# One attention stage, nine tiles: the order of the query tiles and of their masks

## The chip, the cores and the metric

The kernel runs on one NeuronCore of a Trainium2 chip (trn2). The time is the device time of one execution in microseconds (us). Engines are named as in the profile: PE is TensorE's matmuls, PEld its weight loads, DVE VectorE, ACT ScalarE, POOL GpSimd, SP the queue that issues most DMAs.

## The reference, cut to what matters

Two trunk layers of a streaming encoder for 1024 prompt tokens and 32 sample tokens. The change touches the first layer's attention alone, which is sparse: an indexer scores all keys, each query keeps the best 256 (40 for the sample), and only those enter a softmax with a distance penalty.

```python
score = where(admissible, sum_h relu(qi . ki) * wi, -inf)
_, sel = top_k(score, n_sel)
logits = q . k[sel] / 8 - slope * abs(q_pos - sel)     # 16 heads, 4 key heads
out = softmax(logits) @ v[sel]
```

A query sees keys up to the end of its chunk of 64, so a tile of 128 queries at place t sees at most 128 * (t + 1) keys.

## The kernel before, in words

**Stages.** The kernel is a chain of phases with barriers between them: index projection, `mixer_a` (the first attention), `out_norm` (output projection), a feed-forward phase, and the same for the second layer. `mixer_a` first computes the scores, then finds each query's threshold in 31 rounds of bisection while PE does the projections, and then runs the loop that the change touches. That loop ends the phase; its matmuls are plain fp32.

**The attention loop.** There are nine query tiles: 0 to 7 of 128 prompt tokens each, and `SAMPLE` (number 8) of 32. Each takes eight steps `g`, so `STEPS` is 72; a step does two heads (m = 0 and 1) of one tile. Before, the tile is `g // 8`: 0, 1, ... 7, sample. Every engine runs the same loop over g, in software pipeline:

- PE in step g: transposes two pieces of the probabilities of step g-2 (`turn_over`, L628), multiplies queries by keys for step g (`logits`, L613), then multiplies values and transposed probabilities of step g-2 (`multiply`, L647), with its further transposes between; in every second step it also transposes a finished output (`turn_outputs`, L656).
- DVE in step g: scales a finished output (every second step, L986 and L988), copies odd transposed pieces of g-2 (L979), reads the two heads' logits of g out of PSUM while adding the mask and taking the row's extreme (`read_logits`, L965), and then does two pieces of mask work.
- ACT: exponentials (L731), even transposed pieces (L744, L740, L741), outputs (L753).

`logits(g)` waits until DVE has read both heads of g-1 (`s_read`), because they share PSUM banks. `multiply(g, 1)` waits for DVE's copy. PE, DVE and ACT take their work strictly in the written order.

**The masks.** `masking(t)` turns the scores of tile t (2 to 7) into the mask with the distance in it. It is a generator of seven pieces, all on DVE over 128 * (t + 1) columns: L910, L914, L918 with L919, a scan L924, L928, L933, L938. `mask_sample` (L948 to L957) has six pieces, `settle` (L883 to L899, thresholds of tiles 6 and 7) four. Tiles 0 and 1 need none. Before the change, the step that opens a tile t runs out what is left of the running generator, and then starts the mask of tile t + 2 (with `settle` chained behind the mask of tile 4). `islice(later, 2)` takes two pieces after the reads of each step. A mask of seven pieces is thus spread over the first four of a tile's eight steps, and the last four have none:

```python
if g % 8 == 0 and g < STEPS:
    t = g // 8
    for _ in later: pass
    if t + 2 <= SAMPLE:
        later = itertools.chain(masking(t + 2) if t + 2 < QT else mask_sample(), settle() if t == 2 else ())
...
    read_logits(g, 1)
    for _ in itertools.islice(later, 2): pass
```

**After the loop.** All compute engines pass a barrier, and `out_norm` starts with ACT's and DVE's split of the first output tile (L1687, L1732), then PE (L1673).

Of the kernel before, what the change touches and what calls it, by code (L numbers as in the profile page):

```python
# [21 lines left out]
QT = SEQ // P  # L22
SAMPLE = QT
# [362 lines left out]
def mixer_a(c):  # L386
# [55 lines left out]
    ON_ACT = (6, 7)  # L442
    ON_DVE = (2, 3, 4, 5)
    NA, ND = len(ON_ACT), len(ON_DVE)
    ranked = list(range(2, QT))
    slope = lambda c2, m, h: 2.0 ** (-(4 * (2 * c2 + m) + h + 1) / 2)
    STEPS = 9 * 8

    def score(t):
# [6 lines left out]
    def height(t):  # L456
        return P if t < QT else NEW
# [21 lines left out]

    def heads(g):  # L480

        t, p = divmod(g, 8)
        c2, j, i = p // 4, p // 2 % 2, p % 2
        return t, c2, j, i

    def groups(t):
        b = first_blocks(t)
        return [b[j:j + 4] for j in range(0, len(b), 4)]

    def turns(g):  # L490

        gs = groups(g // 8)
        return [(m, j) for m in (0, 1) for j in range(len(gs))]

    turns_before, act_before, dve_before = [0], [0], [0]
    for g in range(STEPS):
        n = len(turns(g))
# [60 lines left out]
    def tensor(pe):  # L558
# [58 lines left out]
                        mm.then_inc(s_logit, 1)  # L617

        def turn_over(g, k):
            t, n = g // 8, height(g // 8)  # L620
            m, j = turns(g)[k]
            seq = turns_before[g] + k
            pe.wait_ge(s_exp, 2 * g + m + 1)
            if seq >= 2:
                pe.wait_ge(s_pv, seq - 1)
            for x, blk in enumerate(groups(t)[j]):
                key, size = P * (4 * j + x), NEW if blk == VNEW else P
                mm = nc.tensor.transpose(bank(c, 4 + k % 2)[0:size, P * x:P * x + n], prob[0:n, g % 3, m, key:key + size],  # L628
                                         c.ident[0:n, 0:n])
            mm.then_inc(s_tr, 1)  # L630
# [18 lines left out]
            mm.then_inc(s_pv, 1)  # L649

        def turn_outputs(grp):
            t = grp // 4
            n = height(t)
            pe.wait_ge(s_norm, grp + 1)
            for m in (0, 1):
                mm = nc.tensor.transpose(bank(c, 6 + grp % 2)[:, P * m:P * m + n],  # L656
                                         o_nat[0:n, grp % 2, m].rearrange("p i d -> p (i d)"), c.ident[0:n, 0:n])
            mm.then_inc(s_ot, 1)
# [10 lines left out]
        for g in range(STEPS + 3):  # L669
            n = len(turns(g - 2)) if 2 <= g < STEPS + 2 else 0  # L670
# [11 lines left out]
    def scalar(act):  # L682
# [42 lines left out]
                rows(*ROWS_AFTER[sub])  # L725

        def exps(g, m):
            t = g // 8
            L, n, sl = keys_of(t), height(t), g % 3
            act.wait_ge(s_read, 2 * g + m + 1)  # L730
            nc.scalar.activation(prob[0:n, sl, m, 0:L], prob[0:n, sl, m, 0:L], ACT.Exp,  # L731
                                 bias=lowest[0:n, 2 * sl + m:2 * sl + m + 1], scale=-1.0).then_inc(s_exp, 1)

        def copy_turned(g, k):
            t = g // 8
            m, j = turns(g)[k]
            act.wait_ge(s_tr, turns_before[g] + k + 1)
            b = bank(c, 4 + k % 2).rearrange("p (x q) -> p x q", x=4)
            if t == SAMPLE:
                nc.scalar.activation(pt[:, k, 0, 0:NEW], b[:, 0, 0:NEW], ACT.Copy)  # L740
                nc.scalar.activation(pt[0:NEW, k, 1, 0:NEW], b[0:NEW, 1, 0:NEW], ACT.Copy).then_inc(s_cpa, 1)  # L741
            else:
                e = len(groups(t)[j])
                nc.scalar.activation(pt[:, k, 0:e, :], b[:, 0:e], ACT.Copy).then_inc(s_cpa, 1)  # L744

        def take_output(grp):
            t = grp // 4
            c2, j = grp // 2 % 2, grp % 2
            n = height(t)
            act.wait_ge(s_ot, grp + 1)  # L750
            src = bank(c, 6 + grp % 2, 2 * P).rearrange("p (m q) -> p m q", m=2)[:, :, 0:n]
            dst = c.o_col[:, 4 * c2:4 * c2 + 4, P * t:P * t + n].rearrange("p (m j) q -> p m j q", j=2)[:, :, j]
            nc.scalar.activation(dst, src, ACT.Copy).then_inc(s_oe, 1)  # L753

        for x, (t, ch, part) in enumerate(cells):
            n, size = height(t), cell_keys(x)[0]
# [24 lines left out]
        for g in range(STEPS + 3):  # L781
            n = len(turns(g - 2)) if 2 <= g < STEPS + 2 else 0
# [11 lines left out]
    def vector(v):  # L794
# [108 lines left out]
        def masking(t):  # L903

            L, j = keys_of(t), t - 2
            y = score(t)
            tied, order = tie[:, 0:L], rank[:, 0:L]
            nonlocal masks
            v.wait_ge(s_mask, masks)
            nc.vector.tensor_scalar(y, y, level[:, j:j + 1], sign[:, j:j + 1], ALU.subtract, ALU.mult).then_inc(s_mask, 1)  # L910
            masks += 1
            yield
            v.wait_ge(s_mask, masks)
            nc.vector.tensor_scalar(tied, y, 0.0, 0.0, ALU.is_gt, ALU.add, accum_out=count[:, j:j + 1]).then_inc(s_mask, 1)  # L914
            masks += 1
            yield
            v.wait_ge(s_mask, masks)
            nc.vector.tensor_scalar(tied, y, 0.0, None, ALU.is_equal).then_inc(s_mask, 1)  # L918
            nc.vector.tensor_scalar(count[:, j:j + 1], count[:, j:j + 1], -1.0, float(TOPK), ALU.mult,  # L919
                                    ALU.add).then_inc(s_mask, 1)  # L920
            masks += 2
            yield
            v.wait_ge(s_mask, masks)
            nc.vector.tensor_tensor_scan(order, tied, tied, 0.0, ALU.add, ALU.max).then_inc(s_mask, 1)  # L924
            masks += 1
            yield
            v.wait_ge(s_mask, masks)
            nc.vector.scalar_tensor_tensor(out=tied, in0=order, scalar=count[:, j:j + 1], in1=tied, op0=ALU.is_gt,  # L928
                                           op1=ALU.mult).then_inc(s_mask, 1)
            masks += 1  # L930
            yield
            v.wait_ge(s_mask, masks)
            nc.vector.scalar_tensor_tensor(out=tied, in0=y, scalar=0.0, in1=tied, op0=ALU.is_lt,  # L933
                                           op1=ALU.add).then_inc(s_mask, 1)
            masks += 1
            yield
            v.wait_ge(s_mask, masks)
            nc.vector.scalar_tensor_tensor(out=y, in0=tied, scalar=BIG, in1=dist_of(t), op0=ALU.mult,  # L938
                                           op1=ALU.add).then_inc(s_mask, 1)
            masks += 1  # L940
            yield
# [25 lines left out]
                                           lowest[0:n, 2 * sl + m:2 * sl + m + 1]).then_inc(s_read, 1)  # L967

        def copy_turned(g, k):
            t = g // 8  # L970
            m, j = turns(g)[k]
            v.wait_ge(s_tr, turns_before[g] + k + 1)
            b = bank(c, 4 + k % 2).rearrange("p (x q) -> p x q", x=4)
            if t == SAMPLE:
                nc.vector.tensor_copy(pt[:, k, 0, 0:NEW], b[:, 0, 0:NEW])
                nc.vector.tensor_copy(pt[0:NEW, k, 1, 0:NEW], b[0:NEW, 1, 0:NEW]).then_inc(s_cpv, 1)
            else:
                e = len(groups(t)[j])
                nc.vector.tensor_copy(pt[:, k, 0:e, :], b[:, 0:e]).then_inc(s_cpv, 1)  # L979

        def scale_outputs(grp):
            n = height(grp // 4)
            v.wait_ge(s_pv, turns_before[2 * grp + 2])
            o = bank(c, 6 + grp % 2, 260)[0:n].rearrange("p (x d) -> p x d", x=4)
            inv = inverse[0:n, 4 * (grp % 2):4 * (grp % 2) + 4].rearrange("p (x a) -> p x a", a=1)
            nc.vector.reciprocal(inv, o[:, :, 64:65]).then_inc(s_inv, 1)  # L986
            v.wait_ge(s_inv, grp + 1)
            nc.vector.tensor_tensor(o_nat[0:n, grp % 2].rearrange("p m i d -> p (m i) d"), o[:, :, 0:64],  # L988
                                    inv.to_broadcast([n, 4, 64]), ALU.mult).then_inc(s_norm, 1)

        later = ()
        for g in range(STEPS + 3):
            if g % 8 == 0 and g < STEPS:
                t = g // 8
                for _ in later:
                    pass
                if t + 2 <= SAMPLE:
                    later = itertools.chain(masking(t + 2) if t + 2 < QT else mask_sample(), settle() if t == 2 else ())
                if t >= 2:
                    v.wait_ge(s_mask, masks)  # L1000
            n = len(turns(g - 2)) if 2 <= g < STEPS + 2 else 0
            if g >= 4 and g % 2 == 0:
                scale_outputs((g - 4) // 2)
            if n:
                copy_turned(g - 2, 1)
            if g < STEPS:
                read_logits(g, 0)
            if n > 2:
                copy_turned(g - 2, 3)
            if g < STEPS:  # L1010
                read_logits(g, 1)
                for _ in itertools.islice(later, 2):
                    pass
# [1528 lines left out]
```

## Time and profile before

| | us |
|---|---|
| median of 3 runs (lowest to highest) | 3237.25 (3233.51 to 3244.14) |
| the profiled execution, its own time | 3240.52 |
| its span in the trace | 3238.7 |
| PE busy | 3097.0 (96% of the span) |
| DVE busy | 1527.9 (47%) |
| ACT busy | 885.6 (27%) |
| mean granted TensorE clock | 0.972 of full |
| the attention loop in the trace | from 289.98 to 645.92 |

The profiled execution's own time is 1.8 us above its span, and 3.3 us above the median of the three runs. Its mean granted clock is near full speed; the attention loop holds most of what is missing. "Granted clock" 1.00 is 2.4 GHz, 0.50 is 1.2 GHz.

### The profile page before, as it was taken

Reading aid. Unit: us, or ns where it says so; the run is one execution under the profiler, and the core shown is the slowest. Engines: PE = TensorE matmul, PEld = TensorE weight load, DVE = VectorE, ACT = ScalarE, POOL = GpSimd, SP = SyncE. Lnnn points to the kernel's source line nnn. Section 1 sums busy time; section 2 is a strip of 40 time slices with the busy share of each in tenths; the row PEclk is TensorE's granted clock in tenths of the full one; section 3 lists DMA queues with packets and bytes.
Section 4 is the critical chain, followed back from the end, with each engine's and each line's share of the span. In section 5 each row is a group of like instructions: output and inputs, shape, how many; then the busy total and the mean of one; then the engine's idle time right before and its main releaser. Section 6 shows DMA issues by size and latency. Waiting matters only on the chain.

```text
span 3238.7 us, 49137 instructions
## 1 busy us (share of the span) xinstructions
PE 3097.0 (96%) x19621; PEld 2896.2 (89%) x19621; DVE 1527.9 (47%) x2914; ACT 885.6 (27%) x1915; POOL 1020.5 (32%) x495
## 2 busy tenths in 40 slices
PE   8799999999999999999989999988999999999996
PEld 8498777778999999999988999977899999999996
DVE  1897765444533334333464455565454333343335
ACT  2475444443011110011133454453300111100112
POOL 2132000045543333343232221213444433333432
PEclk9898899899999999999999999999999999999998
DMA  2121000012211111111012111111222111111101
GB/s 86 30 63 47 1 1 1 2 71 71 88 53 52 45 45 45 39 52 45 12 64 63 43 49 49 37 40 66 69 84 59 42 53 47 46 45 39 52 0 54
DMA packets 209372, 149.75 MB, mean 46 GB/s; under 512 B 28914, under 2 KB 195764, under 8 KB 209236
## 3 DMA queue, kind: packets, MB, share of 16 engines
q1 hardware_dynamic: 209236, 147.85, 15.3%
q8 instruction: 96, 1.57, 0.2%
q14 instruction: 40, 0.33, 0.0%
HBM read 128.09 MB, written 19.73 MB: 46 GB/s over the span
## 4 chain that ended last, share of the span: by engine, by line
PE 91%; DVE 4%; ACT 2%; issue 1%; POOL 1%; DMA 1%; SPq 0%; POOLq 0%; ACTq 0%; DVEq 0%
PE psum L153 48%; PE psum L2069 16%; PE psum L1673 6%; PE psum L647 5%; PE psum L582 4%; PE psum L613 3%; PE psum L628 2%; PE psum L1261 2%; PE psum L1235 2%; PE psum L1249 1%; PE psum L568 1%; DVE bias L814 1%; PE psum L1210 0%; PE psum L1627 0%; PE psum L1872 0%
## 5 line engine op out<-in xcount | busy, mean ns | idle before, releaser
L153 PE MATMUL psum<-x_hi,w_hi 128*128 128x352 f32 (+1 forms) x3192 | 1041.5, 326 | 25.4 <-DVE gate L2306 15.4
L153 PE MATMUL psum<-x_hi,w_lo 128*128 128x352 f32 (+1 forms) x3192 | 1028.4, 322 | 0.0
L153 PE MATMUL psum<-x_lo,w_hi 128*128 128x352 f32 (+1 forms) x3192 | 1028.2, 322 | 0.0
L122 POOL TENSOR_TENSOR w_hi<-w_raw,zeros 128x1024 fp32r<-128x1024 f32 (+1 forms) x209 | 381.9, 1827 | 1527.3 <-PE psum L153 953.0
L153 PEld LDWEIGHTS psum<-x_hi,w_hi 128*128 128x128 f32 (+1 forms) x3192 | 602.0, 189 | 28.2 <-issue 27.3
L153 PEld LDWEIGHTS psum<-x_lo,w_hi 128*128 128x128 f32 (+1 forms) x3192 | 602.9, 189 | 0.5
L153 PEld LDWEIGHTS psum<-x_hi,w_lo 128*128 128x128 f32 (+1 forms) x3192 | 601.6, 188 | 0.5
L124 POOL TENSOR_TENSOR w_lo<-w_raw,w_hi 128x1024 fp32r<-128x1024 f32 (+1 forms) x209 | 490.2, 2346 | 16.4
L2322 DVE TENSOR_TENSOR gate<-psum,gate 128x352 f32<-128x352 f32 x120 | 63.0, 525 | 749.4 <-PE psum L153 749.4
L2069 PE MATMUL psum<-h_hi,w_hi 128*128 128x352 f32 x1056 | 340.8, 323 | 1.2 <-DVE h_lo L2344 1.0
L2069 PE MATMUL psum<-h_lo,w_hi 128*128 128x352 f32 x1056 | 338.3, 320 | 0.0
L2069 PE MATMUL psum<-h_hi,w_lo 128*128 128x352 f32 x1056 | 338.1, 320 | 0.0
L2293 DVE TENSOR_TENSOR o_col<-psum,o_col 128x352 f32<-128x352 f32 x528 | 263.3, 520 | 157.3 <-PE psum L2069 155.1
L2069 PEld LDWEIGHTS psum<-h_hi,w_hi 128*128 128x128 f32 x1056 | 198.0, 188 | 1.9 <-issue 1.6
L2069 PEld LDWEIGHTS psum<-h_lo,w_hi 128*128 128x128 f32 x1056 | 198.4, 188 | 0.0
L2069 PEld LDWEIGHTS psum<-h_hi,w_lo 128*128 128x128 f32 x1056 | 197.9, 187 | 0.0
L2326 DVE TENSOR_TENSOR h_lo<-gate,h_hi 128x352 fp32r<-128x352 f32 x120 | 197.3, 1670 | 0.0
L647 PEld LDWEIGHTS psum<-valsA,ptA 128*128 128x128 f32 (+1 forms) x1216 | 153.9, 198 | 42.9 <-issue 24.9
L647 PE MATMUL psum<-valsA,ptA 128*128 128x65 f32 (+1 forms) x1216 | 173.1, 288 | 3.6 <-DVE ptA L979 2.7
L2222 ACT ACTIVATE h_hi<-gate 128x352 fp32r<-128x352 f32 x120 | 59.8, 498 | 426.9 <-DVE gate L2322 426.9
L2219 ACT ACT_TABLE_LOAD x20 | 25.7, 1283 | 491.8 <-PE psum L153 491.8
L1446 DVE CUSTOM_DVE_ANT_0 probB<-psum,distB 128x128 f32<-128x128 f32 (+5 forms) x144 | 96.4, 707 | 122.7 <-PE psum L1235 121.8
(461 smaller groups left out, 4113.5 us busy)
## 6 DMA issues: line engine op xcount, KB each, us to landing
w_raw<-in_ffn_w_dram SPq DMA_DIRECT2D x132, 512.0 KB
w_raw<-in_b_w_in_dram SPq DMA_DIRECT2D x24, 512.0 KB
w_raw<-in_ple_w_gate_dram SPq DMA_DIRECT2D x16, 512.0 KB
x_nat<-in_x_prompt_dram SPq DMA_DIRECT2D x8, 512.0 KB, 8.2
w_raw<-in_a_w_in_dram SPq DMA_DIRECT2D x8, 512.0 KB
w_raw<-in_a_w_in_dram SPq DMA_DIRECT2D x16, 256.0 KB
x_rows<-x_rows SPq DMA_DIRECT2D x8, 512.0 KB, 2.6
out_new_b_v_prompt_dram<-valsB SPq DMA_DIRECT2D x8, 512.0 KB, 3.3
```

The costliest lines, as they stand in the source:

```text
L122: nc.gpsimd.tensor_tensor(c.w_hi[s][:, 0:kc], c.w_raw[s][:, 0:kc], zero, ALU.add).then_inc(c.split[s], 1)
L124: nc.gpsimd.tensor_tensor(c.w_lo[s][:, 0:kc], c.w_raw[s][:, 0:kc], c.w_hi[s][:, 0:kc].bitcast(F32), ALU.subtract).then_inc(c.split[s], 1)
L153: last = c.nc.tensor.matmul(out, w, x, start=(n == 0), stop=(n == 3 * len(terms) - 1))
L582: mm = nc.tensor.matmul(o, x[s][:, k, :], y[:, k, piece(t)], start=(j == 0), stop=(j == 23))
L613: mm = nc.tensor.matmul(c.psum[0:n, 1024 * m + a:1024 * m + a + size], queries[rows, 4 * c2 + 2 * i + j, q:q + n], keys[rows, c2, key:key ...
L628: mm = nc.tensor.transpose(bank(c, 4 + k % 2)[0:size, P * x:P * x + n], prob[0:n, g % 3, m, key:key + size], c.ident[0:n, 0:n])
L647: mm = nc.tensor.matmul(c.psum[0:n, at:at + 65], pt[0:size, k, x, 0:n], vals[0:size, blk, 2 * c2 + m, :], start=(j == 0 and x == 0), stop= ...
L1446: nc.vector.tensor_tensor_reduce(prob[:, sl, m, 0:L], c.psum[:, 1024 * m:1024 * m + L], dist[:, o:o + L], slope(h), -LOWEST, ALU.add, ALU.min,
L1673: mm = nc.tensor.matmul(out, o[t % 2][:, u, 0:n], ww[:, cols], start=(j == 0 and x == 0), stop=(j == KC - 1 and x == 2))
L2069: mm = nc.tensor.matmul(o, w[s][:, m, :], h[:, j, piece(t)], start=(j == 0 and k == 0), stop=(j == 1 and k == 2))
L2293: nc.vector.tensor_tensor(o, src, o, ALU.add).then_inc(s_da, 1)
L2326: nc.vector.tensor_tensor(h_lo[:, j, piece(done)], gate[:, 1, piece(done)], h_hi[:, j, piece(done)].bitcast(F32), ALU.subtract).then_inc(s ...
```

## The change

The order of the tiles becomes a table, and everything that took `g // 8` as the tile looks it up. The masks are built by one generator over all tiles, in the order of the table, and it no longer stops at a tile's end: two pieces follow each step's reads until all are made. A step that opens a tile makes what is missing of that tile's mask first. No instruction's shape and no count changes.

```diff
+    TILES = (1, 2, 0, 3, SAMPLE, 4, 5, 6, 7)
     def heads(g):
-        t, p = divmod(g, 8)
-        c2, j, i = p // 4, p // 2 % 2, p % 2
-        return t, c2, j, i
+        p = g % 8
+        return TILES[g // 8], p // 4, p // 2 % 2, p % 2
...
-            t = g // 8
+            t = TILES[g // 8]
...
-        later = ()
+        made = {0, 1}
+        def all_masks():
+            settled = False
+            for t in TILES:
+                if t < 2:
+                    continue
+                if t in ON_ACT and not settled:
+                    settled = True
+                    yield from settle()
+                yield from mask_sample() if t == SAMPLE else masking(t)
+                made.add(t)
+        later = all_masks()
         for g in range(STEPS + 3):
             if g % 8 == 0 and g < STEPS:
-                t = g // 8
-                for _ in later:
-                    pass
-                if t + 2 <= SAMPLE:
-                    later = itertools.chain(masking(t + 2) if t + 2 < QT else mask_sample(), settle() if t == 2 else ())
+                t = TILES[g // 8]
+                while t not in made:
+                    next(later, None)
                 if t >= 2:
                     v.wait_ge(s_mask, masks)
```

`ON_ACT` is (6, 7). The line `t = TILES[g // 8]` stands for the same edit in `turns`, `turn_over`, `turn_outputs`, `exps`, `copy_turned` (ACT and DVE), `take_output` and `scale_outputs`.

## Rows read from the trace of the kernel before

**Rows 1.** The page: engine shares of the chain that ended last.
```profile
PE 91%; DVE 4%; ACT 2%; issue 1%; POOL 1%; DMA 1%; SPq 0%; POOLq 0%; ACTq 0%; DVEq 0%
```

**Rows 2.** Windows, one per tile: length, busy time by engine, clock, DMA.
```profile
core 0: us, PE busy (x) PEld busy (x) DVE busy (x) ACT busy (x) POOL busy (x), PEclk, DMA share, GB/s
289.98:308.91 18.93, 16.58 (x75) 11.98 (x75) 12.00 (x53) 7.62 (x25) 3.75 (x2) 0.55 0.09 29
308.91:339.74 30.83, 30.83 (x128) 22.59 (x127) 16.23 (x58) 11.46 (x29) 0.00 (x0) 0.50 0.00 1
339.74:367.98 28.24, 27.19 (x175) 19.89 (x174) 22.46 (x66) 13.82 (x29) 0.00 (x0) 0.88 0.00 1
367.98:399.33 31.35, 30.91 (x223) 23.37 (x222) 23.85 (x58) 16.69 (x29) 0.00 (x0) 1.00 0.00 1
399.33:442.35 43.02, 40.82 (x298) 32.19 (x297) 26.82 (x64) 21.16 (x34) 0.00 (x0) 1.00 0.00 1
...
548.86:613.17 64.31, 61.92 (x447) 48.53 (x446) 31.90 (x57) 27.68 (x37) 0.00 (x0) 1.00 0.00 1
613.17:645.92 32.75, 30.83 (x261) 23.18 (x260) 11.88 (x62) 12.27 (x43) 0.00 (x0) 0.75 0.01 1
```

**Rows 3.** Windows of two steps each: tiles 0, 1, 2 twice, 3.
```profile
303.91:308.91 5.00, 5.00 (x24) 3.79 (x23) 2.17 (x13) 2.21 (x8) 0.00 (x0) 0.50 0.01 3
327.59:335.83 8.24, 8.24 (x36) 6.18 (x35) 3.01 (x12) 2.96 (x9) 0.00 (x0) 0.50 0.01 2
339.74:347.90 8.16, 8.16 (x38) 5.48 (x37) 4.89 (x16) 3.19 (x8) 0.00 (x0) 0.59 0.00 0
361.77:367.98 6.21, 6.21 (x47) 4.76 (x46) 4.00 (x13) 3.55 (x8) 0.00 (x0) 1.00 0.00 0
391.38:399.33 7.95, 7.95 (x59) 6.10 (x58) 4.32 (x12) 4.24 (x8) 0.00 (x0) 1.00 0.01 2
```

**Rows 4.** Timeline of DVE in tile 2, a packed stretch's ends: start, length.
```profile
349.18 0.16 DVE L986 RECIPROCAL inverseA<-psum 128x4 f32<-128x4 f32 x1
...
352.78 0.55 DVE L979 COPY ptA<-psum 128x384 f32<-128x384 f32 x1
```

**Rows 5.** Groups of DVE, 341 to 490 us: the mask work of tiles 4 to 7.
```profile
L924 DVE TENSOR_TENSOR_SCAN rankA<-tieA 128x640 int16<-128x640 bf16 (+3 forms) x4 | 7.6, 1891 | 0.1
...
L928 DVE SCALAR_TENSOR_TENSOR tieA<-rankA,countA,tieA 128x640 bf16<-128x640 int16 (+3 forms) x4 | 4.3, 1081 | 0.0
L933 DVE SCALAR_TENSOR_TENSOR tieA<-bias,tieA 128x640 bf16<-128x640 f32 (+3 forms) x4 | 4.1, 1024 | 0.1
L938 DVE SCALAR_TENSOR_TENSOR bias<-tieA,dist 128x640 f32<-128x640 bf16 (+3 forms) x4 | 4.1, 1021 | 0.0
L914 DVE TENSOR_SCALAR_CACHE_REDUCE tieA<-bias 128x640 bf16<-128x640 f32 (+3 forms) x4 | 4.1, 1020 | 0.1
L910 DVE TENSOR_SCALAR bias<-bias,levelA,signA 128x640 f32<-128x640 f32 (+3 forms) x4 | 2.8, 710 | 0.0
...
L890 DVE TENSOR_SCALAR_CACHE_REDUCE tieA<-bias,aboveA 128x896 bf16<-128x896 f32 (+1 forms) x2 | 2.4, 1210 | 0.0
L918 DVE TENSOR_SCALAR tieA<-bias 128x640 bf16<-128x640 f32 (+3 forms) x4 | 2.4, 589 | 0.0
```

**Rows 6.** Timeline of DVE in the loop's first steps.
```profile
292.52 1.50 DVE L918 TENSOR_SCALAR tieA<-bias 128x384 bf16<-128x384 f32 x1
```

**Rows 7.** Windows at two changes of the granted clock.
```profile
291.50:292.00 0.50, 0.50 (x6) 0.32 (x4) 0.47 (x2) 0.21 (x1) 0.50 (x1) 0.74 0.00 0
346.00:346.50 0.50, 0.50 (x5) 0.42 (x3) 0.28 (x1) 0.00 (x0) 0.00 (x0) 0.65 0.00 0
```

**Rows 8.** Timeline of PE: logits of tile 7, of the sample's third and last steps.
```profile
605.05 1.99 PE L613 MATMUL psum<-keysA,o_col 64*128 64x512 f32 x8
...
626.10 0.47 PE L613 MATMUL psum<-keysA,o_col 64*32 64x128 f32 x8
...
637.92 0.74 PE L613 MATMUL psum<-keysA,o_col 64*32 64x128 f32 x8
```

More of the change, by code:

```diff
@@ L490, in turns @@
     def turns(g):
-        gs = groups(g // 8)
+        gs = groups(TILES[g // 8])
         return [(m, j) for m in (0, 1) for j in range(len(gs))]
@@ L619, in turn_over @@
         def turn_over(g, k):
-            t, n = g // 8, height(g // 8)
+            t = TILES[g // 8]
+            n = height(t)
             m, j = turns(g)[k]
@@ L651, in turn_outputs @@
         def turn_outputs(grp):
-            t = grp // 4
+            t = TILES[grp // 4]
             n = height(t)
@@ L734, in copy_turned @@
         def copy_turned(g, k):
-            t = g // 8
+            t = TILES[g // 8]
             m, j = turns(g)[k]
@@ L746, in take_output @@
         def take_output(grp):
-            t = grp // 4
+            t = TILES[grp // 4]
             c2, j = grp // 2 % 2, grp % 2
@@ L969, in copy_turned @@
         def copy_turned(g, k):
-            t = g // 8
+            t = TILES[g // 8]
             m, j = turns(g)[k]
@@ L981, in scale_outputs @@
         def scale_outputs(grp):
-            n = height(grp // 4)
+            n = height(TILES[grp // 4])
             v.wait_ge(s_pv, turns_before[2 * grp + 2])
@@ L989, in scale_outputs @@
                                     inv.to_broadcast([n, 4, 64]), ALU.mult).then_inc(s_norm, 1)
-        later = ()
+        made = {0, 1}
[10 more added lines that the diff above has]
+        later = all_masks()
         for g in range(STEPS + 3):
             if g % 8 == 0 and g < STEPS:
-                t = g // 8
-                for _ in later:
-                    pass
-                if t + 2 <= SAMPLE:
-                    later = itertools.chain(masking(t + 2) if t + 2 < QT else mask_sample(), settle() if t == 2 else ())
+                t = TILES[g // 8]
+                while t not in made:
+                    next(later, None)
                 if t >= 2:
```

## The prediction

> **What bounds the kernel now.** I read the page first: the chain that ended last is PE for 91% of the span [rows 1], so an edit counts where it makes PE wait, do more, or run at another clock. The change touches one stage, so next come windows over the attention loop, cut where the first logits matmul (L613) of each tile starts [rows 2]. Two things show. From tile 4 on PE is busy nearly throughout at clock 1.00, and DVE has room: 26.8 of 43.0 us in tile 4, 31.9 of 64.3 in tile 7. In the small tiles it is otherwise. Tiles 0 and 1 run at clock 0.50 (1.2 GHz), and in tiles 2 and 3 DVE is busy 22.5 of 28.2 and 23.9 of 31.4 us: with the masks it is nearly as full as PE.
>
> Then two steps of each small tile, free of mask work or almost [rows 3]: a step is 2.50 us in tile 0, 4.12 in tile 1 (both at the half clock), 3.10 in tile 2 and 3.97 in tile 3 (full clock). Last, where the clock changes [rows 7]: it falls at about 291.7, when the pipeline is still filling and PE has had gaps between short logits; it rises at about 346.3, in the second step of tile 2, whose logits are 384 columns wide, although PE was busy without a gap through all 30.83 us of tile 1. In the last window, the sample's, its mean is 0.75 [rows 2], so it falls again there, under the sample's short matmuls.
>
> **The change part by part.** Nothing is removed or added: PE's matmuls, DVE's pieces and ACT's are the same. What moves is (a) who is neighbour to whom, hence the clock and the pipeline's fill and drain, and (b) the time at which DVE makes the masks. No DMA is issued in the loop's order, POOL does nothing in it past its start, and the one new kind of wait, `s_mask` at a tile's opening, is on DVE's own finished work: cost nil.
>
> *The masks' places.* With two pieces a step and no pause, 52 pieces take steps 0 to 25. Steps 0 to 7 (tile 1) take those of tiles 2 and 3 and two of the sample; steps 8 and 9 the rest of the sample's; steps 10 to 25 all of tiles 4 to 7 and `settle`. Before, tiles 6 and 7's masks ran while tiles 4 and 5 were computed, where DVE had room. Now they fall into the slots of tile 0 and early tile 3. So in steps 10 to 25 I add up DVE, which works in order:
> - Mask pieces: the rows shown sum to 7.6 + 4.3 + 4.1 + 4.1 + 4.1 + 2.8 + 2.4 + 2.4 = 31.8 us [rows 5], the tiny ones (counts, accumulator reads, the rest of `settle`) about 1.8 more. Packed, an instruction starts some 0.05 us before the recorded end of the one before, over some 36 of them: 31.9.
> - The steady part of a step. In tile 2, 349.18 to 352.78 held one step and two pieces of tile 4 [rows 4]; less those (0.88 + 0.82, overlapping: 1.58) and counting the output's scaling half, 1.75 is left. The same step busy time by windows is 2.00 [rows 3], unpacked; in tile 0 1.08, packed 0.96. By step: 10 to 15 (tile 2) 6 x 1.75 = 10.5; 16 and 17 (reads of tile 0, copies of tile 2) 2 x 1.2; 18 to 23 6 x 0.96 = 5.8; 24 and 25 (reads of tile 3, copies of tile 0) 2 x 1.75. Sum 22.2.
> - Together 54.1 us for sixteen steps, 3.4 a step. PE alone would need 3.1 in tile 2, 2.7 in steps 16 and 17 (its logits narrower), 2.5 in tile 0 even at the half clock, and 3.7 in steps 24 and 25 at it (2.5, with 2.0 us of 512-column logits in place of 0.8): 46.4. DVE is late, so PE's odd-piece product waits for DVE's copy, and each step is DVE's. I take 54.1; bounds are 46.4 (all hidden) and 58 (unpacked).
>
> *The front, from the loop's start to the last own step of tile 3.* Before: 18.93 + 30.83 + 28.24 + 31.35 = 109.35 us [rows 2]. After:
> - Steps 0 to 7, tile 1 first. In tile 0 the first three steps took 18.93 - 5 x 2.50 = 6.4 us, half of it a DVE queue with one 1.50 us piece ahead of the first copy [rows 6]. With 256 columns reads and logits are each some 0.3 to 0.4 longer: 7.7. I take the clock as falling all the same. Five steps at 4.12: 20.6. Sum 28.3. DVE needs 1.5 plus at most 1.9 here: hidden under PE at the half clock.
> - Steps 8 and 9 as the first two of tile 2 before: 8.2 [rows 3], with the rise in the second.
> - Steps 10 to 25: 54.1. Tile 0's low load lets the clock fall, but DVE's queue hides that.
> - Steps 26 to 31 of tile 3: 6 x 3.97 = 23.8. The clock has to rise again under 512-column logits; I take 0.9 for a late rise (between nothing and one cold half step, 2.0).
>
> 115.3, so +5.9 us.
>
> *The back.* Before, tile 4, tile 7 and the sample with drain: 43.02 + 64.31 + 32.75 = 140.1. After:
> - The sample behind tile 3: two steps with tile 3's products, 3.97 less the wide logits, plus the sample's: 3.4 each; six of its own at (637.92 - 626.10) / 5 = 2.4 [rows 8]: 21.0.
> - Tile 4: its first two steps hold the sample's products and start at the half clock. Before they held tile 3's, 2.9 each (3.97 less the 1.0 of half the 1.99 for 1024 columns [rows 8]); the sample's are 1.7. That is -2.4, and half a cold first window, in which logits of 640 columns and products double, gives +1.8. 43.02 - 0.6 = 42.4.
> - Tiles 5 and 6 keep their neighbours.
> - Tile 7 ends the loop. A step is 8.2 ((64.31 + 1.5) / 8: two of the eight held tile 6's products, an eighth less of some 6.2 each). Up to its last logits 56.1; then that step, 8.2; two steps with no logits, whose first transposed piece is then waited for (+0.4 each): 8.2 - 2.0 + 0.4 = 6.6 and 5.6; output, about 1.6 (a DVE scaling, a transpose, a copy). Sum 78.1.
>
> 141.5, so +1.4 us. The barrier up to `out_norm`'s first matmul stays; before, PE came into it at half clock, now at full, and I expect it to fall in the gap all the same: nil, bounds -2.1 and +2.
>
> **Sum:** +5.9 + 1.4 = +7.3, 0.23%. The profiled execution would be 3240.5 + 7.3 = 3247.8; it stands 3.3 above the median of the runs, so the median would be 3237.25 + 7.3 = 3244.6, say 3245. What a measurement of this kernel can tell from no change is about 0.3%, 9.7 us, so my likeliest case is "no difference to tell", on the slow side.
>
> **The rivals.**
> 1. *Slower by over 0.3%: the clock falls while tile 2's products still run.* In steps 10 to 17 DVE stretches PE's steps from 3.1 to about 3.5 us, 4.4 in step 15 (scan of tile 5). PE's two falls before came in gaps and under short matmuls [rows 7, 2]. If it falls before step 16, PE's tile-2 steps (2.7 warm) cost up to 5.4, above DVE's 2.9: +2.5 for each. From 2.4 us of this on (one such step) the time is over the bound; with two, +12.3, 3249.5. Against it: once up in tile 2 the clock stayed up, with PE waiting for some 1 us of 28 [rows 2]. Late rises in tiles 3 and 4 act in the same direction. Chance 0.33.
> 2. *The masks are hidden anyway:* 46.4 in place of 54.1, so -0.4, 3237. For it: with 22.5 us of DVE in tile 2 PE was still busy 27.2 of 28.2 [rows 2]. Against it: packed DVE work is simply longer than the steps. 0.12.
> 3. *The clock is not lost at the start.* Tile 1's logits are twice as wide as tile 0's. Held at 1.00, steps 3 to 9 would be DVE's, 2.8 to 3.1 us: about -10, net -3, 3234. Against it: the fall at 291.7 came when only two logits had run, and the gaps stay. 0.08. The Trainium skill, "TensorE: Matmul & The Clock Gate", Part 1, says that sustained matmul activity releases the throttle. By that rule tile 1 would rise in its second step, and this rival would hold; the trace disagrees, since 30.83 us of gapless work stayed at 0.50 [rows 2]. Its Part 4 says that transposes do not count as such activity, which would fit, and no run here shows it.
> 4. *Faster by over 0.3%* needs rivals 2 and 3 together: 0.04.
>
> My own case holds 0.43. **Range:** rival 3 below with 3234, the first rival's two cold steps plus unpacked DVE (+4) and late rises above, 3256: 3234 to 3256. Faster 0.04, within 0.3% 0.59, slower 0.37.
>
> **What the profile would show.** Right: in steps 10 to 25 DVE busy nearly without a break and PE waiting on L979 and L965, some 54 us; tile 0's slot about 23 us where it was 18.9; tile 1 at 0.50; three rises (tiles 2, 3 and 4). No mask piece after tile 3's second step. Wrong: a clock of 1.00 in tile 1, a clock of 0.50 with PE busy throughout in steps 16 and 17, or DVE with idle time before L979 there. If the whole loop is shorter than its 356 us of before, a term of the sum is mis-sized, tile 0's slot first.

## The result: 12 us slower, and the profile after

The changed kernel takes 3253.76 us (median of 7 runs, 3249.03 to 3260.02); the kernel before took 3240.14 in 7 runs beside it. The ratio is 1.0038 with a 95% interval of 1.0023 to 1.0054, that is +12.3 us (+7.5 to +17.5); this figure, and not the 13.6 between the two medians, is used from here on. No change lies outside the interval; the 0.3% (9.7 us) that the prediction took as its bound lies inside it. The profiled execution took 3250.73 us with a span of 3249.0, 10.3 above the span of before. Of these, 2.8 lie ahead of the loop, in work that the change doesn't touch (the first L613 starts at 292.80 instead of 289.98); after the loop nothing is added (its first L1685 starts at 659.68, before's L1673 stood at 649.27). So the loop itself is 7.4 us longer in this pair of executions. Line numbers in rows of the changed kernel and of the experiments are a little higher from the mask code on (the copy L979 of before is L980 in the changed kernel).

The windows by tile, in the order of the run (tiles 1, 2, 0, 3, sample, 4, then 7 up to its last step, then that step and the drain); columns as in [rows 2]:

```profile
core 0: us, PE busy (x) PEld busy (x) DVE busy (x) ACT busy (x) POOL busy (x), PEclk, DMA share, GB/s
292.80:318.77 25.97, 22.73 (x113) 15.91 (x113) 20.31 (x63) 9.92 (x24) 3.75 (x2) 0.67 0.07 21
318.77:344.56 25.79, 24.68 (x175) 18.27 (x174) 25.17 (x78) 13.65 (x29) 0.00 (x0) 1.00 0.00 1
344.56:370.34 25.78, 22.86 (x109) 17.61 (x108) 23.96 (x72) 9.59 (x30) 0.00 (x0) 0.59 0.00 1
370.34:405.88 35.54, 33.40 (x204) 23.52 (x203) 24.46 (x58) 15.82 (x29) 0.00 (x0) 0.87 0.01 1
405.88:425.34 19.46, 19.46 (x189) 14.72 (x188) 9.17 (x54) 9.69 (x35) 0.00 (x0) 0.80 0.01 1
425.34:471.48 46.14, 43.95 (x279) 31.75 (x278) 19.03 (x57) 20.07 (x37) 0.00 (x0) 0.86 0.01 1
577.99:634.18 56.19, 54.10 (x390) 42.41 (x389) 27.53 (x49) 24.40 (x33) 0.00 (x0) 1.00 0.00 1
634.18:656.10 21.92, 19.61 (x149) 16.63 (x148) 7.74 (x14) 6.89 (x11) 0.00 (x0) 1.00 0.00 1
```

Read beside [rows 2]. Tile 0 is the cheapest tile, and its slot (third row) takes 25.8 us where it took 18.9, fill included. DVE is busy 24.0 of these 25.8, and 25.2 of 25.8 in tile 2's: these are the slots in which work queues up on it. The clock column tells the rest: 0.67 in tile 1, since it rose inside that tile (at 311.7), where before it stayed at 0.50; 0.59 in tile 0's slot; 0.87 and 0.86 in tiles 3 and 4, which had 1.00 in the kernel before. The middle of the run is where it was lost.

Where DVE's queue meets PE, in the timeline of the changed kernel's steps 16 and 17 (start, length, engine and line; the bracket is idle time and who ended it):

```profile
345.42 1.02 DVE L929 SCALAR_TENSOR_TENSOR tieA<-rankA,countA,tieA 128x768 bf16<-128x768 int16 x1
346.36 0.18 DVE L987 RECIPROCAL inverseA<-psum 128x4 f32<-128x4 f32 x1
346.91 0.55 DVE L980 COPY ptA<-psum 128x384 f32<-128x384 f32 x1
347.51 0.88 PE L648 MATMUL psum<-valsA,ptA 128*128 128x65 f32 x6 [1.64 <-DVE ptA L980]
...
349.93 2.82 PE L648 MATMUL psum<-valsA,ptA 128*128 128x65 f32 x12
```

PE stands still for 1.64 us for a copy of 0.55 us, since DVE has a scan and L929 of tile 5's mask ahead of it. This step still runs at clock 1.00. The clock falls at 349.2, where step 17 begins: four logits of 128 columns take 0.80 us there, and took 0.49 at 344.56. Half-microsecond windows just behind this fall, at the rise, and just behind the second fall (clock: third figure from the end):

```profile
349.50:350.00 0.50, 0.50 (x5) 0.28 (x3) 0.50 (x2) 0.26 (x1) 0.00 (x0) 0.50 0.00 0
376.50:377.00 0.50, 0.30 (x2) 0.16 (x2) 0.50 (x1) 0.00 (x0) 0.00 (x0) 0.99 0.00 0
383.50:384.00 0.50, 0.50 (x4) 0.50 (x3) 0.01 (x1) 0.24 (x2) 0.00 (x0) 0.50 0.00 0
```

The second fall, at 383.3, comes behind a wait of the same kind, for the last mask pieces of tile 7:

```profile
379.92 1.22 DVE L939 SCALAR_TENSOR_TENSOR bias<-tieA,dist 128x1024 f32<-128x1024 bf16 x1
...
382.35 1.11 PE L648 MATMUL psum<-valsA,ptA 128*128 128x65 f32 x8 [1.35 <-DVE ptA L980]
...
385.52 1.72 PE L613 MATMUL psum<-keysA,o_col 64*128 64x512 f32 x4
```

A third stretch at 1.2 GHz lies over the end of the sample and the first steps of tile 4 (from 417.5 to 437.9, in tile 4's third step). The logits of tile 4's third step, 2.51 us where tile 4 at full clock has 1.35:

```profile
434.96 2.51 PE L613 MATMUL psum<-keysA,o_col 64*128 64x512 f32 x8
...
442.41 1.35 PE L613 MATMUL psum<-keysA,o_col 64*128 64x512 f32 x8
```

### The profile page after: what moved, and what is told of

Same layout as the page of the kernel before. It is cut to its first block, busy times and chain, and to the rows that moved or that the text cites. A ratio compares the mean times of both kernels' runs of the same rounds, so it can differ in the third digit from the quotient of the medians.

```text
span 3249.0 us, 49137 instructions
## 1 busy us (share of the span) xinstructions
PE 3101.9 (95%) x19621; PEld 2898.0 (89%) x19621; DVE 1529.4 (47%) x2914; ACT 885.3 (27%) x1915; POOL 1020.1 (31%) x495
## 4 chain that ended last, share of the span: by engine, by line
PE 90%; DVE 5%; ACT 2%; issue 1%; POOL 1%; DMA 1%; SPq 0%; POOLq 0%; ACTq 0%; DVEq 0%
PE psum L153 48%; PE psum L2081 16%; PE psum L1685 6%; PE psum L648 4%; PE psum L582 4%; PE psum L613 2%; PE psum L1273 2%; PE psum L629 2%; PE psum L1247 2%; PE psum L1261 1%; PE psum L568 1%; DVE bias L815 1%; PE psum L1222 0%; PE psum L1639 0%; DVE probA L966 0%
## 5 line engine op out<-in xcount | busy, mean ns | idle before, releaser
L153 PEld LDWEIGHTS psum<-x_hi,w_hi 128*128 128x128 f32 (+1 forms) x3192 | 602.3, 189 | 28.1 <-issue 27.3
```

The source lines that it names most:

```text
L153: last = c.nc.tensor.matmul(out, w, x, start=(n == 0), stop=(n == 3 * len(terms) - 1))
```

## The experiments

Twelve kernels, each timed in five rounds; a difference in us is (ratio - 1) x 3240, with its interval. "Against before" is meant where nothing else is said.

### Parting the change: masks, sample, front

The change has three parts: the masks' pace, the sample in the middle, and the front order 1, 2, 0, 3. To put masks where I want them, the generator is replaced by a table of places:

```diff
+        PLACES = {0: (2, 3), 1: (4, "settle"), 3: (5, SAMPLE), 5: (6,), 6: (7,)}
+        running = []
+        def mask_of(x):
+            yield from settle() if x == "settle" else mask_sample() if x == SAMPLE else masking(x)
+            made.add(x)
+        def pieces(n):
+            while n and running:
+                try:
+                    next(running[0])
+                    n -= 1
+                except StopIteration:
+                    running.pop(0)
...
+                running.extend(mask_of(x) for x in PLACES.get(g // 8, ()))
...
-                for _ in itertools.islice(later, 2):
-                    pass
+                pieces(2)
```

**Masks only.** Edit to the changed kernel: `TILES = (0, 1, 2, 3, 4, 5, 6, 7, SAMPLE)`, generator as changed.

> Old tile order (0 to 7, sample), but the masks built without pause, as in the change. My theory (DVE's queue binds where mask pieces fall into small tiles): tiles 0 and 1 run at the half clock, their steps of 2.5 and 4.1 us hide two pieces each, so only tile 2 (steps 16 to 23), which now carries the masks of tiles 6 and 7, some 16 us, is bound by DVE: 8 x 1.75 + 16 = 30 us where it took 28.2. Loop +2 to +4 us against before. Rival (the early masks are the whole loss): +10 us or more, and the order costs nothing. Rival (the order is the whole loss): 0.

Measured: 3243.07 us, ratio 1.0013 (1.0001 to 1.0026), +4.2 us (+0.3 to +8.4). Tile 2's slot, the one with the masks of tiles 6 and 7:

```profile
337.27:372.90 35.63, 30.83 (x175) 22.57 (x174) 31.93 (x76) 13.76 (x29) 0.00 (x0) 0.81 0.00 0
```

35.6 us against 28.2 [rows 2], with DVE busy 31.9. The mechanism and the median are as expected; the slot is 7.4 us longer where I had 1.8, and the clock falls in it as well (0.81). Part of this the execution made up by a rise within tile 1 (at 329.9, before at 346.3): tiles 0 to 2 together took 82.3 us, before 78.0. Neither rival holds, that of no cost only just (+0.3): the pace costs, but not the whole 12 us.

**Order only.** The changed order with the table above.

> The changed tile order, but each mask is built while the same tile is computed as before the change (2 and 3 with tile 1, 4 and settle with tile 2, 5 and the sample's with tile 3, 6 with tile 4, 7 with tile 5). My theory: the DVE waits of tile 0's and tile 3's slots go, 5 to 8 us less than the changed kernel; what is left against before is the seam from the sample to tile 4 at the half clock, +3 to +5 us. Rival (the masks are the whole loss): equal to before. Rival (the order is the whole loss): equal to the changed kernel, +13.

Measured: 3238.37 us, ratio 1.0000 (0.9985 to 1.0015). By the median the rival "equal to before" holds, and my +3 to +5 is at the edge of the interval; the kernel is 12.3 us under the changed one, where I had 5 to 8. The windows of tiles 2, 0 and 3 say more:

```profile
317.15:342.59 25.44, 24.14 (x176) 18.06 (x175) 22.52 (x67) 13.80 (x29) 0.00 (x0) 1.00 0.00 1
342.59:356.69 14.10, 14.06 (x110) 11.29 (x109) 8.63 (x49) 9.42 (x29) 0.00 (x0) 1.00 0.00 1
356.69:387.63 30.94, 28.98 (x203) 21.25 (x203) 27.03 (x75) 15.87 (x29) 0.00 (x0) 1.00 0.01 1
```

Without mask pieces, tile 0 in the third place takes 14.1 us, not 25.8, at clock 1.00. PE is busy 14.06 of 14.10: a step of tile 0 is 1.5 us, and the clock doesn't fall. That was nowhere in my prediction, which had 2.5 us a step "even at the half clock".

**Sample only.** Order 0, 1, 2, 3, sample, 4 to 7: `PLACES = {0: (2,), 1: (3,), 2: (4, "settle"), 3: (5, SAMPLE), 5: (6,), 6: (7,)}`.

> Only the sample moves: order 0, 1, 2, 3, sample, 4, 5, 6, 7, masks of tiles 2 to 7 with the tiles they were built with before, the sample's with tile 3. My theory: the sample's short matmuls let the clock fall in front of tile 4, whose first two or three steps run at 1.2 GHz, and the loop ends with two steps of tile 7 without logits: +3 to +5 us against before (the changed kernel's trace has 143.7 us for these tiles where before had 140.1). Rival (place of the sample costs nothing): 0.

Measured: 3245.38 us, ratio 1.0014 (1.0004 to 1.0023), +4.5 us (+1.3 to +7.5), as expected. Tile 4's slot is 46.0 us at a mean clock of 0.87:

```profile
415.03:461.00 45.97, 43.77 (x279) 31.58 (x277) 26.09 (x66) 20.06 (x36) 0.00 (x0) 0.87 0.00 1
```

**Front only.** Order 1, 2, 0, 3, 4 to 7, sample: `PLACES = {0: (2, 3), 1: (4, "settle"), 3: (5,), 4: (6,), 5: (7,), 6: (SAMPLE,)}`.

> Only the front moves: order 1, 2, 0, 3, 4, 5, 6, 7, sample, each mask with the tile it was built with before (3 with tile 1). My theory: no DVE queue in tile 0's slot; the front takes some 107 us where before took 109.35: -2 us, unless the clock falls before tile 2's last products, then +2. Rival (the front order costs): +5 or more.

Measured: 3231.49 us, ratio 0.9972 (0.9960 to 0.9983), -9.1 us (-13.0 to -5.5): a gain over four times what I expected. Tile 1's slot and tile 0's:

```profile
293.19:322.87 29.68, 26.98 (x113) 19.33 (x113) 20.70 (x62) 10.12 (x25) 3.75 (x2) 0.54 0.06 18
...
351.12:365.21 14.09, 14.05 (x110) 11.29 (x109) 8.62 (x49) 9.43 (x29) 0.00 (x0) 1.00 0.01 1
```

The gain is there even with tile 1 at the half clock from 295.4 on: tile 0 behind tile 2 is computed at 2.4 GHz. The three parts alone give +4.2, +4.5 and -9.1; together they would be about 0, and the change has +12.3. By the medians the masks' pace thus costs 12 us with the new order and 4 with the old one: the parts are not independent. (The interval of the second, +0.3 to +8.4, just meets that of the change, +7.5 to +17.5.)

### Is it the pace?

**One piece.** The changed kernel with one number changed: 52 pieces then take 52 steps and every mask is still made in time.

```diff
-                for _ in itertools.islice(later, 2):
+                for _ in itertools.islice(later, 1):
```

> The changed kernel with one mask piece after each step's reads instead of two: 52 pieces over 52 steps, same tile order, same generator. My theory (the loss is two pieces a step falling into the slot of tile 0, where they keep DVE's queue longer than PE's work and PE's idle time lets the clock fall): tile 0's slot holds only eight pieces of small masks, some 14 to 17 us instead of 25.8, and the kernel is 8 to 14 us faster than the changed one, level with the kernel before or up to 3 us under it. Rival (the new order itself costs): no more than 4 us faster than the changed kernel.

Measured: 3244.09 us, ratio 1.0005 (0.9992 to 1.0018), +1.6 us, 10.7 less than the changed kernel. The rival falls. Tile 0's slot, and tile 4's:

```profile
346.77:361.52 14.75, 14.48 (x110) 11.45 (x109) 12.42 (x64) 9.42 (x29) 0.00 (x0) 1.00 0.00 1
411.49:465.22 53.73, 51.67 (x279) 38.02 (x277) 26.61 (x68) 20.02 (x36) 0.00 (x0) 0.71 0.00 1
```

The first is as forecast, 14.8. The second is the sample's bill in a bad execution: 53.7 us for tile 4, since the clock came back only at 442.8, in the fifth step, after 41 us at 1.2 GHz in which PE had hardly a gap.

**After, filled.** Is it the clock or the queue that costs in tile 0's slot? The extra matmuls, whose result nobody reads, go into PSUM bank 3, free while a tile has at most 512 keys:

```diff
+        FILL = {g: 2 for g in range(14, 26)}
+        def fill(g):
+            for _ in range(FILL.get(g, 0)):
+                nc.tensor.matmul(bank(c, 3), c.x_hi[:, 0, 0:P], c.x_hi[:, 0, 0:512], start=True, stop=True)
...
                 logits(g)
+                fill(g)
```

> The changed kernel with two extra matmuls of 512 columns after the logits of steps 14 to 25, their result unused (some 0.43 us a step at full clock, in time in which PE waits for DVE). It parts the two halves of the loss. If the clock's fall is what costs at tile 0, it stays at 1.00 there and the loop is 4 to 8 us shorter than the changed kernel's. If DVE's queue alone costs, the clock stays up and the loop is as long as the changed one, within 2 us, since each of these steps still ends with DVE.

Measured: 3253.70 us, ratio 1.0048 (1.0032 to 1.0064), +15.6 us, so no better than the changed kernel. The fill held the clock up to 367.5, through most of tile 0's slot:

```profile
348.74:367.50 18.76, 15.87 (x107) 12.37 (x106) 18.31 (x57) 7.65 (x23) 0.00 (x0) 1.00 0.00 1
```

At 1.00, DVE is busy 18.31 of 18.76 us. The whole slot, from 348.74 to 373.17, took 24.4 us, against 25.8 in the changed kernel, where nearly all of it ran at 0.50. So in tile 0's slot the queue is the cause and the clock a companion. Neither branch of the expectation held for the whole loop: behind the slot the clock was at half from 367.7 to 374.5 and from 381.3 to 391.5 (tile 3's slot took 36.8).

The changed kernel's own trace bounds what its falls cost. From 349.2 to 376.5, at the half clock, DVE is busy 25.1 of 27.3 us, so a faster PE could have saved at most the 2.2 between; the second stretch, 3.45 us of gapless work at half, can hide at most 1.7. Together that is an estimate of at most some 4 us, of the 16.6 by which tiles 2, 0 and 3 took longer than in order-only's profile (87.1 against 70.5).

### What the front order is worth, and the clock in tile 1

**Front, filled.** The front-only kernel with `FILL = {0: 4, 1: 4, 2: 4, 3: 4, 4: 1, 5: 1, 6: 1, 7: 1}`.

> The order 1, 2, 0, 3 to 7, sample with each mask at its old tile (the front-only kernel), and extra matmuls of 512 columns, unused, after the logits of the first steps: four in each of steps 0 to 3, one in each of 4 to 7. My theory (tile 1's steps are 4.1 us only because the clock fell in the pipeline's fill): the clock stays up or rises within tile 1, whose steps become 2.7 to 2.9 us; 5 to 8 us less than the front-only kernel. Rival (the fill's gaps let the clock fall anyway, and extra work at half clock costs): 2 to 5 us more than front-only.

Measured: 3222.69 us (3221.62 to 3223.32 in five runs), ratio 0.9944 (0.9931 to 0.9957), -18.1 us; 9.1 less than front-only. Tile 1's slot:

```profile
295.04:317.43 22.39, 20.58 (x132) 14.82 (x132) 19.99 (x62) 9.80 (x24) 3.77 (x2) 1.00 0.07 24
```

The clock doesn't fall before the sample (at 621.6), and tile 1 takes 22.4 us instead of 29.7. The other thing to see is the spread: 1.7 us over five runs, where front-only has 10 (3226.3 to 3236.6) and order-only 22 (3231.5 to 3253.3).

**Front, one piece.** The changed generator with one piece a step, sample last.

> The front-only order with the sample last and one mask piece per step throughout. My theory: PE's waits for DVE in tile 2 (2.6 us behind the scan and its neighbours in the front-only kernel) mostly go: 0 to 3 us less than front-only, about 9 to 12 us under the kernel before. Rival (the pairs never mattered here): equal to front-only.

Measured: 3232.52 us, ratio 0.9974 (0.9964 to 0.9983), -8.4 us: equal to front-only. In its trace tile 2's slot is 23.7 us, 4.5 less than in front-only's profile, in which the clock rose only inside tile 2. By the medians the rival holds, but intervals of some 6 and 8 us can't tell my 0 to 3 us from nothing; the next kernel can.

**Best.** The last two joined, and `FILL` 2 in steps 66 to 70.

> The front-only order with one mask piece per step, the extra matmuls of the front-filled kernel in steps 0 to 7, and two more in each of the sample's steps 66 to 70 at the loop's end. My theory: as the front-filled kernel, less some 2 us of PE's waits in tile 2, and the sample's last steps at 1.00 (2.2 us each instead of 2.6): 19 to 23 us under the kernel before. Rival (the extra work in the sample only costs): level with the front-filled kernel or 1 us above.

Measured: 3222.53 us, ratio 0.9945 (0.9932 to 0.9958), -17.8 us, level with front-filled. The fill in the sample didn't hold the clock (it fell at 618.1), so it only cost: the rival's number came true. But its reason is half the story. In these two profiles the clock is at 1.00 from the loop's start to the sample, with the same fill, and tiles 1 to 7 take 303.5 us with one piece a step (292.10 to 595.55) and 306.7 with two (295.04 to 601.73): the pairs do cost 3.2 us there. From the sample's first logits to `out_norm` it is 38.0 against 34.2: the sample's fill took the gain back. This and front-filled are the fastest of all the kernels here.

**Old order, filled.** Order and masks of before, `FILL = {0: 4, 1: 4, 2: 4, 3: 2, 4: 1, ... 15: 1}`.

> The order of the kernel before (0 to 7, sample) and its masks, with extra matmuls of 512 columns after the logits: four in steps 0 to 2, two in step 3, one in each of 4 to 15. If the front order's worth is only that tile 0 is computed while the clock is up, then with the clock held from the start the old order loses nothing: tile 0's slot some 14 to 15 us, tile 1's 20 to 22, 14 to 19 us under the kernel before, within 3 us of the front-filled kernel. Rival (the order has a worth of its own): 6 us or more above the front-filled kernel.

Measured: 3226.23 us, ratio 0.9954 (0.9941 to 0.9968), -14.9 us. Tiles 0 and 1:

```profile
295.18:310.07 14.89, 14.60 (x93) 10.90 (x93) 11.56 (x53) 7.57 (x24) 3.77 (x2) 1.00 0.12 36
310.07:330.06 19.99, 19.24 (x136) 14.29 (x135) 15.51 (x58) 11.16 (x29) 0.00 (x0) 1.00 0.01 1
```

14.9 and 20.0 us, where before had 18.9 and 30.8 [rows 2]. The front order's 9 us is thus mostly the clock: with the clock held it is worth some 3 us, and the two intervals overlap. This kernel also has 26 extra matmuls and front-filled 20; at 0.27 us each (below) that is 1.6 of the 3.

### The sample's place

**Order only, filled.** Order-only with the front's fill and `FILL` 2 in steps 34 to 39.

> The changed tile order with each mask at its old tile (the order-only kernel), and extra matmuls in steps 0 to 7 and, two each, in the sample's steps 34 to 39. My theory (the sample costs in the middle because the clock falls in front of tile 4): tile 4's slot is 41 to 43 us instead of 46 to 54, the clock stays at 1.00 there, and the kernel is within 3 us of the front-filled one, 15 to 19 us under before. Rival (the sample's place costs by the drain of tile 7 and not by the clock): 4 us or more above the front-filled kernel.

Measured: 3234.26 us (3225.94 to 3251.95), ratio 0.9990 (0.9974 to 1.0006), -3.2 us. My expectation failed: the clock fell at 403.9, inside the filled sample, and tile 4's slot stayed at 46.1. The rival's number came true (14.9 above front-filled), but since the clock wasn't held, the run says nothing for its reason, the drain.

**Sample, filled.** `FILL` 5 in steps 33 to 39 instead.

> As the order-only filled kernel, but five extra matmuls instead of two in each of the sample's steps, and in step 33: some 1.07 us a step at full clock. My theory (what costs behind the sample is the clock in tile 4's first steps, which with two extra matmuls still fell and whose rise came late in some executions): the clock now stays at 1.00 through the sample; tile 4's slot is 40 to 41 us instead of 45.9, the sample's slot some 23 to 25, the median 3222 to 3228, and the runs lie within 5 us of each other instead of 26. Rival (the clock falls whatever fills the sample, or the place costs otherwise): tile 4's slot stays above 45 us, the median at 3234 or above.

Measured: 3231.97 us (3228.14 to 3232.99), ratio 0.9970 (0.9959 to 0.9982), -9.7 us. The sample and tile 4:

```profile
387.68:413.76 26.08, 26.08 (x224) 19.32 (x223) 9.07 (x54) 9.64 (x35) 0.00 (x0) 1.00 0.01 2
413.76:455.53 41.77, 38.63 (x280) 29.00 (x278) 25.90 (x66) 19.90 (x37) 0.00 (x0) 1.00 0.00 1
```

and the fill of one step in its timeline, between two groups of products:

```profile
401.84 1.43 PE L623 MATMUL psum<-x_hi 128*128 128x512 f32 x5
403.20 0.98 PE L654 MATMUL psum<-valsA,ptA 128*32 128x65 f32 x8
```

The clock holds, tile 4 takes 41.8 us instead of 46.1, and the spread shrinks from 26 us to 4.9: the sample's cost behind it is the clock. The median is 4 us above my range. Five extra matmuls take 1.36 us (401.84 to 403.20) where I had 1.07, which makes 9.5 us for seven steps instead of 7.5, and tile 4 took 41.8 for my 40 to 41. Sample and tile 4 together take 67.9 us in this profile, and 65.6 in the changed kernel's, without the fill. So a sample in the middle was paid for in both ways tried here. Behind the loop's end the next phase started at the half clock whichever tile came last (before until 653.5, changed until 663.3).

## Why the prediction was right in the loop and wrong in the verdict

The measured 3253.8 lies in the range of 3234 to 3256, the direction was right, and for the profiled pair the loop's +7.3 came out as +7.4. The forecast by the medians was +7.3, the measured +12.3 (+7.5 to +17.5), and "within 0.3%" at 0.59 was the wrong favourite: by the ratio it is 0.38% slower, though the interval reaches down to 0.23%. That the sum fits one pair of executions is luck in good part, since terms missed on both sides: the front came out at 113.1 us for my 115.3, the back at 143.7 for my 141.5.

- *The masks' places.* Right: steps 10 to 25 carry all of tiles 4 to 7, DVE is busy 51.6 of their 54.2 us, and PE waits for L980 (seven times, 4.3 us). The term of 54.1 us came out at 54.2 (19.9 for the last six steps of tile 2, 25.8 for tile 0, 8.5 for the first two of tile 3), though not by its parts: tile 0's slot, "about 23", was some 3 us longer, and the other two together as much shorter.
- *What the masks displaced.* This is the step that failed, though the total of +7.3 doesn't use it: "PE alone would need ... 2.5 in tile 0 even at the half clock ... 46.4". I took the half clock in tile 0 as given. Without the masks it is 1.5 us a step at 1.00, and the slot is 14.1 (order-only) instead of 25.8. So the price of the pace was not 54.1 - 46.4 = 7.7 us but, by the medians of order-only and the changed kernel, 12.3; and rival 2, priced at -0.4, is mispriced: tile 0 alone would have taken 14.1 us in it, not the 20 that the 46.4 holds for it. Holding a cost against a wrong alternative hid that the order had something to give.
- *Tile 1.* "I take the clock as falling all the same" was right. That it stays down was right for some executions alone: it rose in tile 1 at 311.7 here, so that the tile took 25.97 us instead of my 28.3 (although its first three steps took 9.3 for my 7.7), and tile 2 began at full clock (5.9 us for its first two steps, where I had 8.2). Of six profiles with tile 1 first, two pieces or one, and no fill there, three rose inside it and three in tile 2. This luck hid 4.7 us of loss in the profile.
- *Rival 1* (a fall with tile 2's products still to come), which I gave 0.33, happened for one of its two steps. Steps 16 and 17 took 4.64 and 4.08 us where I had 2.9 each. Step 16 ran at 1.00: its excess is the 1.64 us wait behind the scan. Step 17 ran at 0.50 without a gap on PE: 1.2 us more, where I had priced 2.5 for such a step. The last six steps of tile 3, with the second wait (1.35) and the second fall, took 27.1 for my 24.7. That the rival's price with two steps, +12.3, is the measured figure is chance.
- *The signs.* The prediction named three things that would show it wrong, and all of them came, at least in part: the clock reached 1.00 in tile 1, step 17 ran at 0.50 with PE busy throughout, and DVE waited in it for PE (0.70 us at 352.79, and 0.48 at 354.15 in the next step). The rises came in tiles 1, 3 (twice) and 4, where I had 2, 3 and 4. The total agreed all the same, which is why such signs are worth more than a total.
- *The sample and tile 4.* 19.5 + 46.1 us against 21.0 + 42.4: the clock rose in tile 4's third step, not the first. The term of +1.8 for "half a cold first window" was too small, and no row of before gave it; in six profiles with the sample in the middle and no held clock, the rise came 3.4, 11.9, 12.2, 12.5, 12.6 and 31 us after tile 4's first logits. The price by the median is +4.5 (sample only) where I had +1.4 for the back.
- *The drain*, 78.1 us, came out at 56.19 + 21.92 = 78.1. *The barrier* behind it: nothing, as taken.
- *Rival 3's rule.* The Trainium skill's "TensorE: Matmul & The Clock Gate", Part 1, has sustained activity release the throttle. Here a busy PE didn't bring the clock back for 30.8 us in tile 1 before [rows 2], nor for 41 us over the sample and tile 4 in the one-piece kernel (busy 40.0 of 40.9). With the fill in the loop's first steps the clock didn't fall in tile 1 at all.
- *The falls.* The first two, at 349.2 and 383.3, follow waits of 1.64 and 1.35 us for a DVE copy within 2 us. The third, at 417.5 under the sample, follows no gap (PE is busy 19.46 of 19.46 us there), so a gap is not what all of them need. The Trainium skill, "TensorE: Matmul & The Clock Gate", section "A second HAM failure mode", tells of another kernel in which frequent short idle times between groups of matmuls made the clock go down and up again. The first two falls would fit it and the third doesn't; no run here parts the wait from the rest.

Shown by runs: the pace costs 10.7 to 12.3 us in the new order (one-piece and order-only) and 4.2 in the old; the front order gives 9.1; the sample costs 4.5, and what it costs behind it is the clock. Open: how much of the 12.3 is DVE's queue and how much the two falls in front of the sample. The filled changed kernel lost the clock elsewhere and doesn't part them; by the estimate above the queue has most of it. Open too: why the clock comes back early in one execution and late in the next. The parts' intervals are each 8 to 10 us wide, so their sum could be off by some us too.

## What to carry to other kernels

When work on a second engine is taken in fixed portions per step, the portions have to fit the smallest step, not the mean: making the masks as early as possible put the largest under the cheapest tile. One portion instead of two gave back 10.7 us of 12.3 with a one-character edit. And price a move against what the place would do without it, at either clock: the place that the masks filled was the one where the new order had its gain.

## What the runs showed of the hardware that I had not expected

- When the granted clock comes back is not the same from execution to execution. Order-only and front-only give all engines the same work in tiles 1, 2 and 0; in one profile the clock was back at 310.1, 19 us after the loop's start, in the other at 329.5, after 36. This goes with the spread of the times: 10 us in front-only, 22 in order-only, 26 in order-only filled, but 1.7 in front-filled, where the clock doesn't fall before the sample. In order-only filled the slowest execution (3251.95) has a mean clock of 0.973 and the fastest (3225.94) 0.982. Twenty extra matmuls in the pipeline's fill (some 0.27 us each, by the five that took 1.36) are worth 9 us.
- A PE without a gap can lose the clock: with two extra 512-column matmuls a step it fell in the sample at 403.9, although PE was busy for all of the 15.7 us before; with five a step it stayed at 1.00.
- The loop's start moved between 289.98 and 295.37 us over profiles of kernels that are identical up to there: 5 us that no comparison of two single profiles should count.
